# Experts in pairs of 64-slot half tiles, weights as the moving operand, fetched when the expert changes

## What was changed

Slots are given out in half tiles of 64, so each expert begins on a multiple of 64 and 55 half tiles suffice; they are laid out as four chains of 14, in order of experts. A position computes two half tiles side by side, one of each of two chains: 28 positions. Layer one has the 64 turned slots of a half tile as the stationary operand, in one half of the array's columns, and moves 512 columns of weights; the two halves alternate and write the two halves of the PSUM partitions. The product is now turned by two transposes and a copy of VectorE. TensorE does layer one of a position, the turning of the next rows, layer two of the position before, and the turning of the product. Each chain has its own weight buffers, three of the four large ones in memory of earlier stages. Weights come by an indirect DMA on GpSimd's queue; where a chain stays with its expert, the row numbers are out of bounds and nothing is fetched. The result's store moves from ScalarE's queue to SyncE's.

```diff
-SLOT_TILES = (2 * NT + NEXP * (P - 1)) // P
+HALF_T = 64
+HALVES = (2 * NT + NEXP * (HALF_T - 1)) // HALF_T
+CHAINS = 4
+CHAIN = -(-HALVES // CHAINS)
+SLOT_TILES = CHAINS * CHAIN * HALF_T // P
+SKIP_ROW = 2 * NEXP * P
...
+            do(dve.tensor_copy(flat_i, flat))
+            do(dve.tensor_scalar(high_i[:, :], flat_i, 6, None, ALU.arith_shift_right))
+            do(dve.tensor_copy(high[:, :], high_i[:, :]))
+            do(dve.tensor_scalar(chain[:, :], high[:, :], float(CHAIN), None, ALU.is_ge))
+            for n in range(2, CHAINS):
+                do(dve.scalar_tensor_tensor(chain[:, :], high[:, :], float(n * CHAIN), chain[:, :], ALU.is_ge, ALU.add))
+            do(dve.scalar_tensor_tensor(flat, high[:, :], float(2 * P - HALF_T), flat, ALU.mult, ALU.add))
+            do(dve.scalar_tensor_tensor(flat, chain[:, :], float(HALF_T - 2 * P * CHAIN), flat, ALU.mult, ALU.add))
+            do(dve.tensor_copy(flat_i, flat))
...
-            do(dve.tensor_tensor(cmp35[:, :, :], tile_no[:, :].unsqueeze(2).to_broadcast([P, SLOT_TILES, NEXP]),
-                                 ends[:, :].unsqueeze(1).to_broadcast([P, SLOT_TILES, NEXP]), ALU.is_ge))
-            do(dve.tensor_reduce(owner[:, :], cmp35[:, :, :], AX.X, ALU.add))
+            shape = [P, 2 * SLOT_TILES, NEXP]
+            do(dve.tensor_tensor(owned[:, :, :], tile_no[:, :].unsqueeze(2).to_broadcast(shape), ends[:, :].unsqueeze(1).to_broadcast(shape), ALU.is_ge))
+            do(dve.tensor_reduce(owner[:, :], owned[:, :, :], AX.X, ALU.add))
             do(dve.tensor_scalar(owner[:, :], owner[:, :], float(NEXP - 1), None, ALU.min))
-            do(dve.tensor_copy(c.owner[:, :], owner[0:1, :]))
+            do(dve.tensor_tensor(held[:, 1:], owner[:, 1:], owner[:, 0:2 * SLOT_TILES - 1], ALU.is_equal))
+            do(dve.memset(held[:, :].rearrange("p (c i) -> p c i", c=CHAINS)[:, :, 0:1], 0.0))
+            do(dve.tensor_scalar(owner[:, :], owner[:, :], float(P), token[:, 0:1], ALU.mult, ALU.add))
+            do(dve.scalar_tensor_tensor(owner[:, :], held[:, :], float(SKIP_ROW), owner[:, :], ALU.mult, ALU.add))
+            do(dve.tensor_copy(c.w_rows[:, :], owner[:, :]))
...
-        w13 = sb("f_w13", [P, RING, 2, KD, DEXP])
-        w2 = sb("f_w2", [P, RING, 2, D])
+
+
+        y_flat, xa_flat = c.y[:, :, :].rearrange("p k t -> p (k t)"), c.xa[:, :, :].rearrange("p k t -> p (k t)")
+        w13_last, w2_rest = sb("f_w13", [P, 2 * KD * DEXP]), sb("f_w2", [P, CHAINS - 1, 2 * D])
+        w13_flat = [y_flat[:, 0:4096], y_flat[:, 4096:8192], xa_flat[:, 0:4096], w13_last[:, :]]
+        w2_flat = [y_flat[:, 8192:10240]] + [w2_rest[:, i] for i in range(CHAINS - 1)]
+        w13 = [t.rearrange("p (w k f) -> p k w f", w=2, k=KD) for t in w13_flat]
+        w2 = [t.rearrange("p (f n) -> p f n", f=2) for t in w2_flat]
         xg, xt, out = sb("f_xg", [P, RING, D]), sb("f_xt", [P, RING, KD, P]), sb("f_out", [P, RING, D])
-        act_t = sb("f_act", [P, RING, 2, P])
+        prod, prod_t = sb("f_prod", [P, RING, DEXP]), sb("f_prod_t", [P, RING, 2, P])
...
-                e = sp.value_load(c.owner[0:1, q:q + 1], min_val=0, max_val=NEXP - 1)
-                wait_reuse(sp, ab_ready[b], i)
-                sp.dma_start(w13[:, b], io["w13"][bass.ds(e, 1)].rearrange("o p w k f -> p (o w) k f")).then_inc(w13_in[b], 16)
-                wait_reuse(sp, o_ready[b], i)
-                sp.dma_start(w2[:, b], io["w2"][bass.ds(e, 1)].rearrange("o p k n -> p (o k) n")).then_inc(w2_in[b], 16)
...
+            def load(out, rows, half_tile):
+                return pool.indirect_dma_start(out, None, rows, bass.IndirectOffsetOnAxis(ap=c.w_rows[:, half_tile:half_tile + 1], axis=0),
+                                               bounds_check=NEXP * P - 1, oob_is_err=False)
...
+            def load_w13(q):
+                i, b = divmod(q, RING)
+                wait_reuse(pool, ab_ready[b], i)
+                for ch in (2 * b, 2 * b + 1):
+                    load(w13_flat[ch], w13_rows, ch * CHAIN + i).then_inc(w13_in[ch], 16)
+
+            def load_w2(q):
+                i, b = divmod(q, RING)
+                wait_reuse(pool, o_ready[b], i)
+                for ch in (2 * b, 2 * b + 1):
+                    load(w2_flat[ch], w2_rows, ch * CHAIN + i).then_inc(w2_in[ch], 16)
+            load_x(0)
+            load_w13(0)
+            load_x(1)
+            load_w2(0)
+            load_w13(1)
+            load_w2(1)
+            for q in range(2, SLOT_TILES):
+                load_x(q)
+                load_w13(q)
+                if q >= 3:
+                    load_w2(q - 1)
+            load_w2(SLOT_TILES - 1)
...
-            def tile(i, b, last):
-                pe.wait_ge(w13_in[b], i * 16 + 16)
+            def layer_one(i, b):
+                for lane in range(2):
+                    pe.wait_ge(w13_in[2 * b + lane], i * 16 + 16)
                 pe.wait_ge(xt_set[b], i * 2 + 2)
                 wait_reuse(pe, prod_set[b], i)
-                for w in range(2):
-                    for f in range(2):
-                        for k in range(KD):
-                            mm = pe.matmul(pab[:, b, w, f * P:(f + 1) * P], w13[:, b, w, k, f * P:(f + 1) * P], xt[:, b, k],
-                                           start=(k == 0), stop=(k == KD - 1))
+                for k in range(KD):
+                    for lane in range(2):
+                        part = slice(HALF_T * lane, HALF_T * lane + HALF_T)
+                        mm = pe.matmul(pab[part, b], xt[:, b, k, part], w13[2 * b + lane][:, k], start=(k == 0), stop=(k == KD - 1))
                 mm.then_inc(ab_ready[b], 1)
-                if not last:
-                    turn(i, 1 - b, b)
-                pe.wait_ge(w2_in[b], i * 16 + 16)
+
+            def turn_prod(i, b):
+
                 pe.wait_ge(prod_set[b], i + 1)
+                for f in range(2):
+                    mm = pe.transpose(pp[:, f], prod[:, b, f * P:(f + 1) * P], c.ident[:, :])
+                mm.then_inc(prod_turned[b], 1)
+
+            def layer_two(i, b):
+                pe.wait_ge(prod_t_set[b], i + 1)
+                for lane in range(2):
+                    pe.wait_ge(w2_in[2 * b + lane], i * 16 + 16)
                 if b == 0:
                     wait_reuse(pe, out_act[1], i)
                     wait_reuse(pe, out_dve[1], i)
@@ -2773,50 +2843,67 @@
                     pe.wait_ge(out_dve[0], i + 1)
                 for half in range(2):
                     for f in range(2):
-                        mm = pe.matmul(po[:, half], act_t[:, b, f], w2[:, b, f, 512 * half:512 * half + 512], start=(f == 0), stop=(f == 1))
+                        for lane in range(2):
+                            part = slice(HALF_T * lane, HALF_T * lane + HALF_T)
+                            mm = pe.matmul(po[part, half], prod_t[:, b, f, part], w2[2 * b + lane][:, f, 512 * half:512 * half + 512],
+                                           start=(f == 0), stop=(f == 1))
                 mm.then_inc(o_ready[b], 1)
-            turn(0, 0)
-            turns(pe, tile)
+
+            def position(i, b):
+                layer_one(i, b)
+                if not is_last(i, b):
+                    turn_x(*following(i, b))
+                if not is_first(i, b):
+                    layer_two(*preceding(i, b))
+                turn_prod(i, b)
+            turn_x(0, 0)
+            positions(pe, position)
+            layer_two(rounds - 1, RING - 1)
...
+            def position(i, b):
+                act.wait_ge(ab_ready[b], i + 1)
+                wait_reuse(act, prod_turned[b], i)
+                act.activation(prod[:, b], pab[:, b, 0], ACT.Silu).then_inc(silu_set[b], 1)
+                if not is_last(i, b):
+                    copy_turned(*following(i, b))
+                if not is_first(i, b):
+                    copy_out(*preceding(i, b))
...
+            def position(i, b):
+                dve.wait_ge(silu_set[b], i + 1)
+                dve.tensor_tensor(prod[:, b], prod[:, b], pab[:, b, 1], ALU.mult).then_inc(prod_set[b], 1)
+                if not is_first(i, b):
+                    copy_out(*preceding(i, b))
+                dve.wait_ge(prod_turned[b], i + 1)
+                wait_reuse(dve, o_ready[b], i)
+                dve.tensor_copy(prod_t[:, b].rearrange("p f t -> p (f t)"), pp[:, 0:2].rearrange("p f t -> p (f t)")).then_inc(prod_t_set[b], 1)
```

More of the change, by code:

```diff
@@ L2535, in phase_e_route @@
         triu = sb("r_triu", [P, P])
-        thr, tile_no, token = sb("r_thr", [P, 10]), sb("r_tile_no", [P, SLOT_TILES]), sb("r_token", [P, T])
+        thr, tile_no, token = sb("r_thr", [P, 2 * T]), sb("r_tile_no", [P, 2 * SLOT_TILES]), sb("r_token", [P, T])
         one16 = sb("r_one16", [P, NEXP])
@@ L2542, in phase_e_route @@
         both, pos, base = sb("r_both", [P, T, NEXP]), sb("r_pos", [P, T, NEXP]), sb("r_base", [P, T + 1, NEXP])
```

(115 more changed lines are left out.)

## The computation

```python
expert_id = g_sel[:, None] * EXPERTS_PER_GROUP + top_i
combine = jnp.sum(jax.nn.one_hot(expert_id, N_EXPERTS, dtype=jnp.float32) * top_w[..., None], axis=1)
a = jnp.einsum('nd,edf->nef', t, p['moe_w1'])     # 1024 -> 256, 16 experts
b = jnp.einsum('nd,edf->nef', t, p['moe_w3'])
act = jax.nn.silu(a) * b * combine[..., None].astype(t.dtype)
return jnp.einsum('nef,efd->nd', act, p['moe_w2']).reshape(Bn, T, D)
```

## Where the time went without the edit

| | |
|---|---|
| median of 3 runs | 2329.55 us (2324.05 to 2330.89) |
| profiled execution | 2324.82 us, span 2322.7 us |
| TensorE busy | 2021.5 us (87%) |
| VectorE, ScalarE, GpSimd busy | 990.3, 685.9, 442.8 us |
| layer one in the experts (L2761) | 2240 instructions, 257.3 us |
| layer two in the experts (L2776) | 280 instructions, 129.0 us |
| each tile's weights | 2048 KB and 1024 KB, 35 tiles |
| each tile's stored result | 512 KB |

### Its profile

One profiled execution on the slowest core, in us unless ns is written; L12 is line 12 of the kernel. 1 busy time (PEld: TensorE's weight loads), 2 busy tenths in 40 slices (PEclk: granted clock), 3 DMA queues, 4 the chain that ended last, 5 costly groups with the idle time before them and its releaser, 6 DMA issues. The chain is left out here.

```text
span 2322.7 us, 56838 instructions
## 1 busy us (share of the span) xinstructions
PE 2021.5 (87%) x24353; PEld 1724.3 (74%) x24353; DVE 990.3 (43%) x2234; ACT 685.9 (30%) x1621; POOL 442.8 (19%) x556
## 2 busy tenths in 40 slices
PE   6899999988839993998989989869898499999986
PEld 1788888868725772898989879768787488888862
DVE  1566555244874334554545545453544300000006
ACT  2301111236545543333423423220222111111113
POOL 0000000005530004444445521212100000000003
PEclk9899999998967986999999989989999599999998
DMA  6233333304213424111112100035321499999967
GB/s 255 73 109 111 104 119 128 104 32 147 92 39 136 167 106 140 51 47 46 42 26 65 44 14 4 19 107 198 115 91 55 190 356 355 356 356 358 355 231 271
DMA packets 114182, 326.00 MB, mean 140 GB/s; under 512 B 18768, under 2 KB 65456, under 8 KB 102704
## 3 DMA queue, kind: packets, MB, share of 16 engines
q1 hardware_dynamic: 81488, 245.83, 29.8%
q0 software_dynamic: 10800, 41.95, 5.0%
q10 hardware_dynamic: 21680, 35.13, 4.4%
HBM read 256.43 MB, written 66.44 MB: 139 GB/s over the span
## 5 line engine op out<-in xcount | busy, mean ns | idle before, releaser
L2761 PEld LDWEIGHTS f_pab<-f_xt,f_w 128*128 128x128 f32 x2240 | 257.0, 193 | 17.4 <-issue 17.4
L2761 PE MATMUL f_pab<-f_xt,f_w 128*128 128x128 f32 x2240 | 257.3, 276 | 0.8 <-ACT f_xt L2791 0.8
L323 PE MATMUL b_ps<-b_h_hi,b_w_lo 128*128 128x512 f32 (+1 forms) x672 | 239.9, 357 | 8.3 <-DVE b_h_lo L397 8.3
L323 PE MATMUL b_ps<-b_h_lo,b_w_hi 128*128 128x512 f32 (+1 forms) x672 | 239.1, 356 | 0.0
L323 PE MATMUL b_ps<-b_h_hi,b_w_hi 128*128 128x512 f32 (+1 forms) x672 | 238.7, 355 | 0.0
L323 PEld LDWEIGHTS b_ps<-b_h_hi,b_w_lo 128*128 128x128 f32 x672 | 128.3, 191 | 26.1 <-issue 8.5
L2017 DVE TENSOR_TENSOR q_zz<-d_two_i,q_pn 128x128 f32<-128x128 f32 x400 | 100.0, 284 | 105.3 <-PE q_pn L1870 104.8
L323 PEld LDWEIGHTS b_ps<-b_h_hi,b_w_hi 128*128 128x128 f32 x672 | 128.1, 191 | 17.6
L323 PEld LDWEIGHTS b_ps<-b_h_lo,b_w_hi 128*128 128x128 f32 x672 | 128.3, 191 | 17.2
L2776 PE MATMUL f_po<-f_w,f_act 128*128 128x512 f32 x280 | 129.0, 603 | 3.8 <-issue 1.0
L2815 DVE TENSOR_TENSOR f_act<-f_act,f_pab 128x256 f32<-128x256 f32 x35 | 14.8, 422 | 256.6 <-ACT f_act L2796 256.6
(11 more groups left out here) (479 smaller groups left out, 4646.7 us busy)
## 6 DMA issues: line engine op xcount, KB each, us to landing
f_w<-in_w SPq DMA_DIRECT2D x35, 2048.0 KB, 9.1
f_w<-in_w SPq DMA_DIRECT2D x35, 1024.0 KB, 9.5
ys_scratch<-f_out ACTq DMA_DIRECT2D x35, 512.0 KB, 8.8
b_wmod<-in_w_mod ACTq DMA_DIRECT2D x16, 1024.0 KB, 6.6
w_first<-in_w_in SPq DMA_DIRECT2D x14, 1024.0 KB, 4.8
sig_scratch<-b_stage POOLq DMA_DIRECT2D x20, 640.0 KB, 3.4
c_bc<-row_scratch SPq DMA_DIRECT2D x20, 512.0 KB, 3.8
su_scratch<-d_stage SPq DMA_DIRECT2D x16, 640.0 KB, 3.2
```

Of the source, the lines that this page charges most:

```text
L323: mm = pe.matmul(ps[j % 2][:, n, 0:width], rounded(wt[:, j // 2, k, (j % 2) * P:(j % 2 + 1) * P]), rounded(ht[:, k, first:first + width]), ...
L2761: mm = pe.matmul(pab[:, b, w, f * P:(f + 1) * P], w13[:, b, w, k, f * P:(f + 1) * P], xt[:, b, k], start=(k == 0), stop=(k == KD - 1))
```

## Forecast, written ahead of the run

TensorE was taken to bound the expert stage (410.38 of 414.90 us). 84 us less from 28 positions for 35 tiles, minus about 8 at the start, 2 to 3 for routing and 2 for draining, gave 2258 us, range 2238 to 2300.

## Timing with the edit

Faster: a run takes 2.7% less time than it did.

The changed kernel takes 2265.45 us (median of 4 runs, 2260.91 to 2268.73), the kernel before 2327.59 (4 runs): a ratio of 0.9732, 95% interval 0.9705 to 0.9759. It is faster by 62 us; 2258 had been predicted, in a range of 2238 to 2300.

A forecast was written before the change was run, and what follows sets the result against it.

The forecast's parts named there:

- The main cause: Expert stage: 28 positions at 11.7 us replace 35 tiles at 11.78, 328 us against 412, 84 us less.
- The two halves overlap: Layer one of the experts: if the array's two column halves overlap, a position costs 11.5 us, say 11.7.
- the way to a slower kernel: Expert stage: halves share all rows and run in turn, position 21.8 us, kernel about 2535 us; slower given 0.20.
- The prediction's own sign of overlap: Another stage's 64x64 matmuls: 16 take 0.47 us, 29 ns each, against 114 for 128 columns; those use different rows too.
- Fetching on a change removes a limit: Expert-stage DMA, share 0.92: fetching on a change only removes that limit; about 260 us at 341 GB/s, under the matmuls.
- The prediction's some 20 fetches: Expert-stage weights: some 20 of the 56 half tiles fetch 3 MB each, 60 MB.
- the price of a position: TensorE, expert stage: 24 x 0.43 + 10 x 0.114 = 11.5 us, say 11.7 with changes of shape.
- At the start 8 us: Expert stage's start: about 8 us lost, as 12 MB of weights stand before the second position.
- Routing grew: Routing stage: more VectorE steps were to cost 2 to 3 us of the gain.
- draining the deeper pipeline: Draining the deeper pipeline was to cost 2 us of the gain.

## Looking back

### Why the prediction was right, and which term was mis-sized

**The main cause.** Slots in steps of 64 instead of 128 need 28 positions of 128 slots instead of 35 tiles, and a position costs TensorE what a tile did: 11.99 us against 11.78. That is 28 x 11.99 = 335.7 against 35 x 11.78 = 412.3, 76.6 us less in a stage where TensorE has no idle time to spare. With the count put back to 36 positions and all else of the change kept, the kernel took 2356.92 us, 1.0146 times the kernel before; so the count carries the whole gain and the new form carries none by itself. One position less, 35 as before, would give about 2345 us (an estimate from the step), 22 us more than the 2323.33 of the kernel before: that is what the new form costs.

**The two halves overlap: right, and it decides.** The prediction made the saving depend on whether two 64-column instructions run side by side although they read the same rows of the array, and named their running one after the other as the way to a slower kernel (2535 us). The trace shows the pairs: starts 0.01 us apart, the next pair 0.43 us later, 32 instructions in 7.01 us. With the order of layer one's loops exchanged, so that neighbours lie in the same half, a single instruction also took 0.43 us, layer one 12.22 us and the kernel 2405.36. The Trainium skill's page "TensorE: Matmul & The Clock Gate", section "Part 3: Packing small matmuls — row/col tiling", has column tiles run concurrently. The trace agrees: two halves in the time of one. The prediction's own sign of overlap, 29 ns for a matmul of 64 columns on a quarter of the array against 114 ns for one of 128 columns, is weaker than it looks: at the same rate 64 columns alone would take 57 ns (an estimate), so only a factor of two was left for overlap. Two is also what the pairs give.

**Fetching on a change removes a limit and is not itself the gain: right.** The kernel before, with a third of its weight bytes left out, stayed at 0.9996 (0.9982 to 1.0011) of its time, its step at 11.79 us. But half tiles need two sets of weights per position, and without the fetching on a change the changed kernel took 2391.81 us: DMA was full at 426 GB/s and a position took 17.2 us. So this part of the change is what lets the smaller tiles be worth anything. The prediction's some 20 fetches were 19: with all 56 half tiles fetching, the software queue carried 214.45 MB instead of 98.09, which is 37 times 3.146 MB.

**The mis-sized term: the price of a position.** The prediction took 24 pairs at 0.43 and ten transposes at 0.114, 11.5 us, and allowed 0.2 for the changes of shape: 11.7. It is 11.99. Each of the four groups of a position takes 0.12 to 0.14 us more than its instructions at those rates: layer one 7.01 for 6.88, the transposes of the rows 1.03 for 0.91, layer two 3.58 for 3.44, those of the product 0.37 for 0.23. Over 28 positions the missing 0.29 us is 8.1 us. The old tile would have told it: its groups begin 7.15, 1.09 and 3.54 us apart in the timeline, and the new position is these groups at nearly the same times and one group more.

**The smaller terms.** At the start 8 us were predicted, and about 9.2 were measured. The first weights came 2.8 us later (16.4 us after the first gather was issued, 13.6 before). The first two positions took 17.01 and 14.89 us, 7.92 more than two steps; but the old stage's first tile had also taken 13.34 us, 1.56 over its step, so 6.4 us are new. That the sum lies near 8 is in part luck. It holds a 5.7 us wait for the second set of weights and, not in the prediction, two things that nearly cancel: the first position has no layer two to do (3.6 us less), and each of the two begins slow. After standing idle for the weights TensorE works at a granted clock of 0.50 and 0.51, that is 1.2 GHz, with a pair every 0.85 us, and then at 1.00. In busy time by stretch, the beginnings of the first and the second position:

```profile
1854.60:1860.50 5.90, 5.85 (x14) 1.92 (x16) 0.00 (x0) 0.00 (x0) 0.00 (x0) 0.50 1.03 426
1860.60:1864.50 3.90, 3.90 (x20) 1.20 (x16) 0.00 (x0) 0.00 (x0) 0.00 (x0) 1.00 1.00 429
...
1871.60:1877.60 6.00, 5.94 (x15) 1.92 (x17) 0.00 (x0) 0.00 (x0) 0.00 (x0) 0.51 1.05 429
1877.60:1882.00 4.40, 4.40 (x24) 1.67 (x21) 0.00 (x0) 0.32 (x1) 0.00 (x0) 1.00 0.84 353
```

The third number from the end is the granted clock: the slower level lasts about 6 us in each, so an estimated 3 us of each position's excess is the clock; the old stage lost 1.56 us once, its first 3.2 us at a granted 0.53.

Routing grew by 1.8 us (from 30.2 to 32.0, start of the stage to the first gather), where 2 to 3 were predicted. From the start of the last layer one to the last copied result it took 16.0 us, 4.0 more than a step; in the kernel before it took 12.7, 0.9 more than a step. So draining the deeper pipeline cost 3.1 us (2 predicted). From the start of the routing on, the two profiles give 1.8 + 2.8 - 67.1 + 0.7 = -61.8 us: routing, first wait, expert stage, last stage. The -67.1 is 76.6 less for the positions, 6.4 more at the start and 3.1 more at the end. The prediction's terms come to a gain of some 72 us, 10 more than the 61.8, and 8 of the 10 are the price of a position. That the median missed by only 7.5 us is in part luck: the prediction started from 2329.55 us, the median of three runs of the kernel before, which with a fourth is 2327.59.

**What the two profiles do not share.** Their spans differ by only 55.6 us, since the profiled run after reached the routing 6.2 us later, through code that the change does not touch. The point at which the profiles of the six kernels reach it ranges from 1789.5 to 1806.2 us. That is not the change; stages are better compared from the routing on.

### What to carry to other kernels

Where a stage of padded tiles is held by TensorE, the count of tiles is what to cut; a half-size tile pays only if two of them run in the time of one, and that needs neighbouring instructions on different halves of the array. Smaller tiles fetch more operand bytes for each row of work, so a spare limit such as DMA has to be priced at the new sizes before it is called spare. A new position is best priced from the measured time of whole groups, change of shape included, and not from the rate within one.

### What was not expected of the hardware

- One half of the array can run ahead of the other. In the run with one half after the other, the second half's first instruction starts at 1979.59 us, ahead of the first half's 14th at 1980.01, though it stands three behind it in the program; three pairs overlap so. The Trainium skill's page "TensorE: Matmul & The Clock Gate", section "Part 3: Packing small matmuls — row/col tiling", has matmuls start in program order. This record shows another order between the halves, and the measurement decides.
- With every half tile fetching its weights, DMA carried 426 GB/s, most of its bytes weight rows of 16 and 8 KB fetched by the indirect DMA (and 426 to 429 in the first fetches of the changed kernel). In the middle of the old stage, whose weights came by plain DMAs, it carried 356 GB/s at a share of 0.96. The rate at which one stage runs nearly full is not the rate that another gets; what makes the difference is not shown.
- The profile page's line of HBM reads is 318.82 MB both with the fetching on a change and with every fetch made, while the software queue's bytes are 98.09 and 214.45 MB. What was really fetched is read from the queue.
